# Order of the gate chain, 64-row turns of cached rows, and fill products in a decoder trunk

## What was changed

- On VectorE and ScalarE the rest of the gate chain (all behind the running maximum) moves from ahead of the convolutions to behind the second one.
- `turn_pairs` turns 64 rows at a time instead of 128: each pair of channels takes sixteen transposes of 64 rows, upper and lower half into a PSUM bank each, and one signal for the pair where there was one for each channel. The loads place the rows so that each half keeps its order. `take_pairs` copies half by half, and all counts on the signal follow.
- The products of zeros between the turns of x go from 0, 2, 5, 6 (ahead of the first turn, and behind the first, second and third) to 4, 2, 2, 4.
- In decode's first group one fill product instead of three stands ahead of the value turn of the last sequence, and two behind it.

```diff
-        pair_bank = lambda q, ch: (4 if q else 1) + ch % 2
+        pair_bank = lambda q, ch, half: (2 if (q, ch) == (1, 2) else 4 if q else 1) + half
...
-        FILL = [{"gates": 3, "cmp": 3, ...
+        FILL = [{"gates": 1, "vals": 2, "cmp": 3, ...
...
-                    sp.dma_start(cms[slot(b)][n % 2 * 64:n % 2 * 64 + 64, n // 2, :], src).then_inc(cm_s_in[slot(b)], 16)
+                    sp.dma_start(cms[slot(b)][n // 4 * 64:n // 4 * 64 + 64, n % 4, :], src).then_inc(cm_s_in[slot(b)], 16)
...
             # ScalarE
             take_third(1, 2)
-            act.wait_ge(gates_in, 3)
-            nc.scalar.activation(rw[32:32 + MH, :], gt, ACT.Exp)
-            ...
+            def rest_of_gates():
+                act.wait_ge(gates_in, 3)
+                nc.scalar.activation(rw[32:32 + MH, :], gt, ACT.Exp)
+                ...
                 if u >= 1:
                     conv_tanh(u - 1)
+                if u == 2:
+                    rest_of_gates()
...
             def take_pairs(q, chs, cx):
-                for ch in chs:
-                    act.wait_ge(cx_turned, 4 * q + ch + 1)
-                    if q > 2 and ch % 2 == 0:
-                        act.wait_ge(cmp_done, 2 * (q - 2) + ch // 2 + 1)
-                    nc.scalar.activation(cx[:, ch // 2, ch % 2, :, :], bank(pair_bank(q, ch)).rearrange("p (n s) -> p s n", s=8), ACT.Copy)\
-                        .then_inc(cx_ready, 1)
+                for c in sorted({ch // 2 for ch in chs}):
+                    act.wait_ge(cx_turned, 2 * q + c + 1)
+                    if q > 2:
+                        act.wait_ge(cmp_done, 2 * (q - 2) + c + 1)
+                    for half in range(2):
+                        dst = cx[:, c, :, :, half * 32:half * 32 + 32]
+                        src = bank(pair_bank(q, 2 * c, half)).rearrange("p (h n s) -> p h s n", h=2, s=8)
+                        nc.scalar.activation(dst, src, ACT.Copy).then_inc(cx_ready, 1)
...
             # VectorE
             nc.vector.tensor_tensor_scan(gm_m, fl, ig, 0.0, ALU.add, ALU.max).then_inc(gates_in, 1)
-            link(nc.vector.tensor_tensor_scan(gb, gmask, fl, 0.0, ALU.mult, ALU.add))
-            ...
+            def rest_of_gates():
+                link(nc.vector.tensor_tensor_scan(gb, gmask, fl, 0.0, ALU.mult, ALU.add))
+                ...
                 conv(u)
                 if u:
                     silu(u - 1)
+                if u == 1:
+                    rest_of_gates()
...
             # TensorE
+            warm(4)
             turn_x(0)
             warm(2)
             turn_x(1)
-            warm(5)
+            warm(2)
             turn_x(2)
-            warm(6)
+            warm(4)
...
-            def turn_pairs(q, src, chs=range(4)):
+            def turn_pairs(q, src, chs):
                 pe.wait_ge(cm_sorted, q + 1)
+                if 4 * q + chs[0]:
+                    pe.wait_ge(cx_ready, {(1, 2): 4, (2, 0): 6}.get((q, chs[0]), 4 * q + chs[0]))
                 for ch in chs:
-                    if 4 * q + ch >= 2:
-                        pe.wait_ge(cx_ready, 4 * q + ch - 1)
                     for a in range(4):
-                        ins = nc.tensor.transpose(bank(pair_bank(q, ch))[:, a * P:(a + 1) * P], src[:, a, ch * P:(ch + 1) * P], ident)
-                    ins.then_inc(cx_turned, 1)
+                        for half in range(2):
+                            r = slice(64 * half, 64 * half + 64)
+                            c = (ch % 2 * 4 + a) * 64
+                            ins = nc.tensor.transpose(bank(pair_bank(q, chs[0], half))[:, c:c + 64], src[r, a, ch * P:(ch + 1) * P], ident[r, r])
+                ins.then_inc(cx_turned, 1)
...
                 step("gates", mm(bank(7)[:, 256:280], s_col(S_TOK + g * P, P)[0:NS, :], gsig[0:NS, :], start=True, stop=True))
                 if g == 0:
                     turn_values(SB)
+                step("vals")
```

More of the change, by code:

```diff
@@ L546, in build @@
         cmp_bank = lambda q, c: (3, 6)[c] if q == SB else c
-        pair_bank = lambda q, ch: (4 if q else 1) + ch % 2
+        pair_bank = lambda q, ch, half: (2 if (q, ch) == (1, 2) else 4 if q else 1) + half
         AUX, ACT_AUX, SHIFT, SUM = [0, 1, 3, 5], [0, 2, 3, 5], 1, 2
-        STEPS = ["gates", "cmp", "u0", "u1", "imp", "u2", "u3", "q0", "u4", "u5", "ct", "u6", "u7", "q1", "new", "u8", "u9", "u10",
+        STEPS = ["gates", "vals", "cmp", "u0", "u1", "imp", "u2", "u3", "q0", "u4", "u5", "ct", "u6", "u7", "q1", "new", "u8", "u9", "u10",
                  "u11", "q2", "pt0", "pt1", "pv0", "pv1", "o"]
         SIGNAL = {"gates": 1, "cmp": 2, "imp": 3, "ct": 4, "new": 5, "pt0": 6, "pt1": 7, "pv0": 8, "pv1": 9, "o": 10}
-        FILL = [{"gates": 3, "cmp": 3, "u0": 1, "u1": 2, "u2": 2, "u3": 2, "q0": 2, "u4": 2, "u5": 2, "ct": 1, "u6": 2, "u7": 2, "new": 3,
+        FILL = [{"gates": 1, "vals": 2, "cmp": 3, "u0": 1, "u1": 2, "u2": 2, "u3": 2, "q0": 2, "u4": 2, "u5": 2, "ct": 1, "u6": 2, "u7": 2, "new": 3,
                  "u8": 2, "u9": 2, "u10": 2, "u11": 2, "q2": 9, "pt0": 4, "pt1": 6, "pv1": 4, "o": 2},
@@ L708, in _ @@
                         sp.wait_ge(stored_kv[n], NT // 2 * 16)
-                    sp.dma_start(cm[:, 0, :, :], O["p_kv_cmp"].rearrange("l b (a p r) x h d -> p (l b a) (r x h d)", p=P, r=2))\
-                        .then_inc(cm_in, 16)
+                    rows = O["p_kv_cmp"].rearrange("l b (x a p r) k h d -> x p (l b a) (r k h d)", x=2, a=4, p=64)
+                    for x in range(2):
+                        sp.dma_start(cm[64 * x:64 * x + 64, 0, :, :], rows[x]).then_inc(cm_in, 16)
                 if g == 6:
@@ L824, in _ @@
             store_state(1)
-            sp.wait_ge(cx_turned, 4 * SB)
+            sp.wait_ge(cx_turned, 2 * SB)
             load_windows(0, (0, 1))
@@ L836, in _ @@
             load_pages((2,))
-            sp.wait_ge(cx_turned, 4 * (SB + 1))
+            sp.wait_ge(cx_turned, 2 * (SB + 1))
             load_windows(0, (2, 3))
@@ L925, in sort_pairs @@
             def sort_pairs(q, src, dst):
-                pool.wait_ge(cm_in, 16)
+                pool.wait_ge(cm_in, 2 * 16)
                 if q:
-                    pool.wait_ge(cx_turned, 4 * q)
+                    pool.wait_ge(cx_turned, 2 * q)
                 for a in range(4):
@@ L965, in sort_sample @@
                 if b >= 2:
-                    pool.wait_ge(cx_turned, 4 * b)
+                    pool.wait_ge(cx_turned, 2 * b)
                 for a in range(4):
@@ L1077, in _ @@
             take_third(1, 2)
-            act.wait_ge(gates_in, 3)
-            nc.scalar.activation(rw[32:32 + MH, :], gt, ACT.Exp)
[L1080 to L1087, removed]
+            def rest_of_gates():
+                act.wait_ge(gates_in, 3)
+                nc.scalar.activation(rw[32:32 + MH, :], gt, ACT.Exp)
+                act.wait_ge(gates_in, 4)
+                nc.scalar.activation(g4[32:32 + MH, :], ge, ACT.Exp, bias=lns_col[0:MH, :])
+                nc.scalar.activation(dec_rows[0:MH, :], wkc[0:MH, :], ACT.Exp).then_inc(gates_exp, 1)
+                act.wait_ge(gates_exp, 2)
+                for a in range(2):
+                    act.dma_start(RB[a, :, :], rw[32 * a:32 * a + MH, :]).then_inc(rows_stored, 16)
             def load_rows(c):
@@ L1460, in _ @@
             nc.vector.tensor_tensor_scan(gm_m, fl, ig, 0.0, ALU.add, ALU.max).then_inc(gates_in, 1)
-            link(nc.vector.tensor_tensor_scan(gb, gmask, fl, 0.0, ALU.mult, ALU.add))
[L1462 to L1476, removed]
+            def rest_of_gates():
+                link(nc.vector.tensor_tensor_scan(gb, gmask, fl, 0.0, ALU.mult, ALU.add))
+                dve.wait_ge(gates_in, 2)
+                link(nc.vector.tensor_tensor(ga, ig, gb, ALU.subtract))
+                link(nc.vector.tensor_tensor(rw[0:MH, :], gb, gm_m, ALU.subtract))
+                by_chunk = lambda a: a.rearrange("h (c t) -> h c t", t=P)
+                link(nc.vector.memset(mprev[0:MH, 0:1], 0.0))
+                link(nc.vector.tensor_copy(mprev[0:MH, 1:NT], by_chunk(gm_m)[:, 0:NT - 1, P - 1]))
+                link(nc.vector.tensor_copy(mlast[0:MH, :], gm_m[:, T - 1:T]))
+                nc.vector.tensor_tensor(by_chunk(gt), by_chunk(rw[0:MH, :]),
+                                        mprev[0:MH, :].unsqueeze(2).broadcast_to([MH, NT, P]), ALU.add).then_inc(gates_in, 1)
+                link(nc.vector.tensor_tensor(wkc[0:MH, :], by_chunk(gb)[:, :, P - 1], by_chunk(gm_m)[:, :, P - 1],
+                                             ALU.subtract))
+                link(nc.vector.tensor_tensor(by_chunk(ge), by_chunk(ga), wkc[0:MH, :].unsqueeze(2).broadcast_to([MH, NT, P]),
+                                             ALU.add))
+                link(nc.vector.tensor_scalar(g4[0:MH, :], ga, LNS, None, op0=ALU.add))
+                nc.vector.tensor_tensor(wkc[0:MH, :], wkc[0:MH, :], mprev[0:MH, :], ALU.add).then_inc(gates_in, 1)
@@ L2395, in _, with turn_sample @@
```

(5 more changed lines are left out.)

## What the kernel has to compute

```python
def project(x, g_pre, w_in, pos):
    u = rmsnorm(x, g_pre) @ w_in            # q_m k_m v_m o_m z_m i_m f_m | q_n kvc kvs kvw g_n z_n
    ...

def mlstm_group(q_m, k_m, v_m, o_m, i_m, f_m, conv_buf, C0, n0, m0, w_conv, b_conv, b_igate, b_fgate):
    qk, new_buf = causal_conv(jnp.concatenate([q_m, k_m], axis=-1), conv_buf, w_conv, b_conv)
    qk = jax.nn.silu(qk)                    # the convolutions
    ...
    ig = (i_m + b_igate)                    # the gate chain: scans over the tokens
    fl = jax.nn.log_sigmoid(f_m + b_fgate)
    h, C, n, m = mlstm_chunked(q, k, v, ig, fl, C0, n0, m0)
    ...

def cmp_sub(kv, w_cmp):                     # kv: cached rows of the decode past, or the prompt's own
    kb = kv.reshape(B, T // D_CMP, D_CMP, 2, KV_HEADS, N_HEAD_DIM)
    first = jnp.einsum('bnpchd,cpde->bnche', kb, w_cmp[:, :D_CMP])
    second = jnp.einsum('bnpchd,cpde->bnche', kb, w_cmp[:, D_CMP:])
    return first, second

# attention over compressed, selected and window rows, prompt and decode
...
y = jnp.concatenate([h_m * silu(z_m), o_n * silu(z_n)], axis=-1) @ w_out
out = x + rmsnorm(y, g_post)
```

## The kernel as it stood

| | before |
|---|---|
| time, median of 3 runs | 1021.46 us (1020.92 to 1022.97) |
| the profiled execution's own time | 1026.41 us |
| its span | 1024.6 us |
| TensorE matmul busy | 1003.8 us, 98% of the span |
| VectorE, ScalarE, GpSimd busy | 470.7, 338.3, 72.2 us |
| mean granted TensorE clock | 0.992 of full speed |
| chain that ended last | TensorE 89%, VectorE 4%, DMA 2%, ScalarE 2%, SyncE's queue 2% |

### One profiled run, no edit

How to read it: one execution, slowest core, us unless ns; L and a number is a source line. 1 busy time by engine, 2 the same in 40 slices (tenths; PEclk the granted TensorE clock), 3 DMA queues, 4 the chain that set the end, 5 groups by cost and what they waited for, 6 DMA issues and landing times.

```text
span 1024.6 us, 14813 instructions
## 1 busy us (share of the span) xinstructions
PE 1003.8 (98%) x5407; PEld 603.3 (59%) x5407; DVE 470.7 (46%) x1164; ACT 338.3 (33%) x824; POOL 72.2 (7%) x179
## 2 busy tenths in 40 slices
PE   8999999999999999999999999999999899999997
PEld 6656654444445555569766566666666788445444
DVE  4286451000112221223253899787877466453552
ACT  5242110000001111112111788787777642122220
POOL 0000000000000001112101111100110530000000
PEclk8999999999999999999999899999999999999999
DMA  9332020030402004136200320000020679544412
GB/s 264 121 145 83 0 83 0 11 95 0 85 1 91 26 22 112 38 92 113 69 0 1 104 63 2 2 1 2 1 84 1 165 213 250 147 124 131 157 57 73
DMA packets 86247, 77.54 MB, mean 76 GB/s; under 512 B 28359, under 2 KB 71667, under 8 KB 86111
## 3 DMA queue, kind: packets, MB, share of 16 engines
q1 hardware_dynamic: 74558, 61.85, 20.8%
q10 hardware_dynamic: 11616, 14.74, 5.3%
HBM read 66.61 MB, written 14.10 MB: 79 GB/s over the span
## 4 chain that ended last, share of the span: by engine, by line
PE 89%; DVE 4%; DMA 2%; ACT 2%; SPq 2%; issue 1%; DVEq 0%; ACTq 0%
PE PS L2268 30%; PE PS L2258 14%; PE PS L2523 10%; PE PS L2339 7%; PE PS L2352 6%; PE PS L2324 6%; PE PS L2181 2%; PE PS L2266 1%; SPq L755 1%; DMA WR<-in_w_out 1%; PE PS L2552 1%; PE PS L2163 1%; PE PS L2209 1%; PE PS L2112 1%; PE PS L2125 1%
## 5 line engine op out<-in xcount | busy, mean ns | idle before, releaser
L2268 PE MATMUL PS<-WR,XT 128*128 128x512 f32 (+1 forms) x768 | 307.3, 557 | 0.0
L2268 PEld LDWEIGHTS PS<-WR,XT 128*128 128x128 f32 x768 | 143.9, 190 | 148.1 <-issue 145.0
L2258 PE MATMUL PS<-XT,WR 128*128 128x352 f32 x576 | 174.9, 461 | 1.8 <-ACT QN L1049 1.8
L2258 PEld LDWEIGHTS PS<-XT,WR 128*128 128x128 f32 x576 | 107.8, 190 | 59.9 <-ACT QN L1049 2.4
L1233 ACT ACTIVATE XT<-XT 128x640 f32<-128x640 f32 (+7 forms) x96 | 69.9, 732 | 2.8 <-DVE XT L1698 2.7
L2324 PE MATMUL PS<-KTR,XT 64*128 64x512 f32 (+3 forms) x352 | 68.7, 506 | 0.0
L1698 DVE CUSTOM_DVE_ANT_1 XT<-PS,KVN 128x640 f32<-128x640 f32 (+6 forms) x84 | 62.0, 764 | 12.1 <-PE PS L2324 11.9
L2339 PE MATMUL PS<-cst,XT 128*128 128x128 f32 x396 | 62.0, 285 | 2.5 <-ACT MT L1246 1.1
L2523 PE MATMUL PS<-WR,KT 128*128 128x512 f32 x128 | 60.9, 597 | 1.1 <-DMA WR<-in_w_out 1.1
L2523 PE MATMUL PS<-WR,QT 128*128 128x512 f32 x128 | 61.3, 600 | 0.0
L2339 PEld LDWEIGHTS PS<-cst,XT 128*128 128x128 f32 x396 | 42.5, 141 | 31.7 <-issue 14.6
(11 more groups left out here) (479 smaller groups left out, 1196.3 us busy)
## 6 DMA issues: line engine op xcount, KB each, us to landing
WR<-in_w_in SPq DMA_DIRECT2D x24, 512.0 KB, 6.3
WR<-in_cache_kv_cmp SPq DMA_DIRECT2D x56, 128.0 KB, 2.5
MT<-row_factors ACTq DMA_DIRECT2D x16, 256.0 KB, 7.5
WR<-in_w_in SPq DMA_DIRECT2D x32, 128.0 KB, 3.2
QN<-in_cache_kv_win SPq DMA_DIRECT2D x8, 512.0 KB, 5.8
out_s_kv_win<-in_cache_kv_win SPq DMA_DIRECT2D x1, 4064.0 KB
out_y_prompt<-MT ACTq DMA_DIRECT2D x7, 512.0 KB, 2.9
XT<-in_x_prompt ACTq DMA_DIRECT2D x6, 512.0 KB, 4.1
```

Source lines behind the costliest of these rows:

```text
L2258: ins = mm(b[:, 0:THIRD], w[:, k, u * P:(u + 1) * P], xt[:, k, third * THIRD:(third + 1) * THIRD], **f)
L2268: ins = mm(b[:, 0:width], xt[:, k, r * P:(r + 1) * P], w[:, k, :], **f)
```

## A guess before measuring

The prediction took TensorE, busy 98% of the span, to bound the kernel almost everywhere. Its terms, 1.3 + 1.8 + 4.5 + 0.9 - 1.4 - 1.0 = 6.1 us off, gave 1015.5 us, range 1012.5 to 1019.5.

## On the chip

Change in run time: -0.56%.

| | before | after |
|---|---|---|
| time, median of 12 runs each | 1023.81 us (1020.92 to 1026.36) | 1017.55 us (1016.69 to 1020.63) |
| ratio | | 0.9944, 95% interval 0.9932 to 0.9957 |
| span of the profiled execution | 1024.6 us | 1015.6 us |
| chain that ended last: TensorE, DMA | 89%, 2% | 93%, 1% |

A forecast was written before the change was run, and what follows sets the result against it.

The forecast's parts named there:

- Gate chain: First projection group: TensorE's 1.84 us wait for a bank ScalarE has not emptied goes, all 1.8 us; gate columns still just in time.
- Head: Ahead of the third turn of x: three of five products of zeros go, about 1.5 us, of which 1.3 us counted.
- Turns: Prompt and decode: sixteen 64-row transposes replace eight full ones, 0.25 us off for each of 18 pairs, 4.5 us.
- hand-overs from VectorE: Decode's preparation: waits of TensorE for VectorE may take 1 us more.
- the copies' coarser hand-over: One signal per pair: the pair's copy (1.08 us) hides behind the products (1.95 us), so no wait should open.
- Decode's fills: Decode's first group: the value turn between fill products hides about 0.9 us, but TensorE meets the w_out load earlier.
- The step that charged 1.4 us to w_out: Decode: the wait for the w_out load, 1.14 us before, swallows the value turn's 0.9 us and the last two turns' 0.5 us.

## Afterwards

### Why the prediction was right, and which of its steps failed

The kernel was forecast 6.1 us faster and became 5.7 us faster (4.4 to 7.0). The main cause is that TensorE lost a wait and some work in a kernel where it is busy 98% of the time. The largest single piece is the 1.84 us wait in the first projection group, which the gate chain's new place removes: with that move alone the kernel took 3.3 us less (2.1 to 4.4), of which the trace shows 2.1 us. That the total came out so near is in part luck: the forecast counted too much for the turns and the head, charged a wait that the trace does not show, and counted nothing for TensorE's clock. The starting point moved as well: the forecast started from a median of 1021.46 us over three executions, and twelve gave 1023.81.

- **Gate chain** (forecast: the 1.84 us wait goes, and the gate rows are still in time). Right: the stretch from the first projection matmul to the gate columns went from 68.33 to 66.30 us, and the rows were ready 1.5 us ahead.
- **Head** (forecast: three fewer products of zeros give 1.3 us). This step failed in its size. The 2.50 us that the forecast read for five such products stood at a clock of 0.50; six of them took 1.60 us in the same trace once the clock had risen (0.79 and then 1.00), so three are worth about 0.8 us there. The time from the scaling of the second tile of x to the first projection matmul was 6.53, 5.93, 6.36 and 5.89 us in four traces with the old products, 6.2 on average, and 5.78, 5.77, 5.25 and 5.26 us in four with the new ones, 5.5: 0.7 us. Part of that is the clock again: all four old heads had a stretch at 0.50, and so had the two new ones of 5.78 and 5.77, while the clock stayed at 1.00 in the other two. With the head alone changed the kernel took 1.8 us less (0.4 to 3.3), but 0.2 us less among executions of like clock (below). The rest of the 1.45 us by which the first projection matmul moved between the traces of the kernel before and the changed kernel is x: its second tile was scaled at 9.74 us before and at 9.04 us after.
- **Turns** (forecast: 18 pairs at 0.25 us each, 4.5 us, less 1 us for hand-overs from VectorE). This step failed, above all in the 1 us. In decode's preparation (from the first turn of the cached rows to the first gate matmul of decode attention) TensorE's busy time did fall by 3.54 us, near the 4.0 us of its 16 pairs. But VectorE, which takes the products and prepares the operands in between, did not get faster (busy for 43.29 us before, 43.15 after), and the waits for it rose by 2.0 us, from 1.30 to 3.32: 1.41 us were left. The prompt's two turns gave 0.16 us instead of 0.5, as the projection tiles behind them got 0.19 and 0.10 us longer. With the turns alone changed the kernel took 1.8 us less (0.6 to 3.1). That the waits are slack is shown by doing every turn twice: they vanish, and the difference between the two kernels grows from 1.4 to 8.2 us, or 4.1 us for each pass. That the copies' coarser hand-over opens no wait was right: the waits for ScalarE are 0.74 us before and 0.77 after.
- **Decode's fills** (forecast: moving the value turn between fills hides 0.9 us, which a longer wait for the load of w_out, the output projection's weights, takes back, with 0.5 us of the last turns). The first half was right: a wait of 0.91 us for VectorE went. From the first gate matmul to the first scores the stretch is 14.67 us, and 15.44 us in each of three kernels with the old order in which w_out was not waited for, so 0.8 us came off. The step that charged 1.4 us to w_out failed for the changed kernel as traced: its matmuls waited 1.14 us before and not at all after. It is not refuted for every execution. In the three traces with the new order the load was late for a weight load each time, by 0.66 and 0.24 us in two, nearly all of it hidden, and the matmuls waited 2.64 us in the third; in the five with the old order they waited 1.14, 0.27 and three times nothing. What sets the landing stays open.

By the traces the parts come to 0.7 + 2.1 + 1.6 + 0.8 = 5.2 us, within the timed interval. The two profiled spans differ by more (9.0 us) because the execution before also had a slower clock in prompt attention (1.95 us), a later x and the wait for w_out.

The timed gain has a share that goes with TensorE's clock. The head, the gate chain and the turns, each changed alone, add up to 6.9 us as timed, more than the whole change with its fills. Each execution has a mean granted clock: its median was 0.995 in the 30 executions of the kernel before that were timed beside the experiments, and 0.998 in the 12 of the changed kernel. Among executions with 0.998 or more the medians are 1021.13 us before (6 executions) and 1017.16 us after (8), 4.0 us apart. So some 4 of the 5.7 us are shown at like clock, and the rest came with a higher clock. Where the other 1.2 us of the 5.2 us read from the traces went stays open. Whether the change raised the clock is not shown. A mean of 0.999 or more stands in 14 of 37 executions with the new products of zeros and in 2 of 63 with the old ones, which points to the head; but the clock also dips in prompt attention, which the change leaves as it was.

### What to carry to other kernels

Time taken off the busiest engine counts only until the next engine in the chain sets the pace: ask for each stretch how much slack the busiest engine has beside it. Doubling the work that was made cheaper shows this, as the waits fill up before the stretch grows. A wait on an engine that is blocked on unrelated work can be removed by reordering alone, and that was the surest gain here. Before a row's time is used as a price, read the clock at which it stood. Before a difference between two traces is credited to an edit, look at stretches that the edit doesn't touch, and at the same stretch in several executions; and compare timed executions of like clock.

### What the runs showed of the hardware

- The granted clock in the head varied from execution to execution. Before, it read 0.50 (1.2 GHz) from 8 to 14 us; TensorE had idled 1.91 us up to 7.12 us. After, it read 0.50 from 12 to 15 us, behind idle times of 1.23 and 0.70 us. In the execution with the new head and the old turns it stayed at 1.00 (2.4 GHz) through similar ones, of 0.80 and 0.70 us:

```profile
12.00:14.00 2.00, 1.41 (x19) 1.16 (x15) 1.99 (x5) 1.94 (x6) 0.00 (x0) 1.00 1.17 338
```

  The changed kernel with doubled turns, whose head has the same instructions, stayed at 1.00 from 8 to 16 us through longer idle times, of 1.51 and 0.70 us. The Trainium skill's "TensorE: Matmul & The Clock Gate", section "What's actually happening", states that the slow start varies between runs of the same kernel; these two traces agree.
- The clock also dipped in prompt attention, where TensorE was busy 97% of the time from 525 to 640 us. In three of eight executions, the one before among them, it read 0.50 (1.2 GHz) for about 7 us, in one more for about 3 us, and in the other four, the one after among them, not at all. Before, the dip began at about 574 us, behind idle times of 0.30 and 0.26 us; the execution after had the same two idle times at the same instructions and kept its clock. Eight microseconds from there, before and after:

```profile
574.00:582.00 8.00, 7.87 (x34) 4.34 (x35) 5.89 (x33) 5.22 (x22) 0.00 (x0) 0.57 0.37 103
570.00:578.00 8.00, 7.42 (x45) 3.97 (x46) 7.48 (x42) 6.73 (x29) 0.06 (x1) 1.00 0.33 100
```

  Prompt attention took 276.92 and 274.97 us in these two, with the same instructions.
- A wait can cost more than its length. Behind the 2.64 us for w_out, in the changed kernel with the turns put back, the clock read 0.50 from 881 to 883 us, and the twelve matmul instructions behind it took 4.42 us to the next start; without that wait, in the kernel with the gate chain's move alone, they took 2.82 us.
